# Half of a hybrid decoder layer's output product moved into the attention stage

## The chip, the core and the metric

The kernel runs on one core of one Trainium2 chip. The metric is the device time of one execution in microseconds (us). Three executions took 2920.70, 2930.03 and 2926.86 us; the median is 2926.86 us.

## The reference: what is computed

One layer of a decoder for 544 tokens: a prompt of 512, and 8 sequences with 4 new tokens each that have 2048 past tokens in a paged cache.

```
h = rms_norm(x)
proj = h @ w_in                     # 2048 -> 9 groups of 512 channels (+ 8 forget logits)
y_pool = multi-scale causal means of group 0
y_lru  = gated linear recurrence of groups 1, 2
y_fox  = softmax attention with a decay per head (8 heads of 64), groups 3 to 5
y_sb   = stick-breaking attention (8 heads of 64), groups 6 to 8
y_cat = rms_norm of each group of 512; concatenated to 2048
x = x + y_cat @ w_out               # 2048 x 2048: the output product
x = x + relu(rms_norm(x) @ w_up) ** 2 @ w_down      # 2048 -> 8192 -> 2048
```

All of it is in fp32. x, the cached keys and values, the decays and the recurrent states come in; x, the new keys and values and the states go out. The pool and recurrence outputs are known before attention begins, so their half of the sum over 2048 channels in `y_cat @ w_out` needs nothing of attention.

## The kernel before

Activations lie with channels on the partitions and 544 tokens along the free axis, in two halves of 272. Each engine has its own program, written out by hand in one order; they meet at semaphores. Three stages follow one another, and `end_stage` lets none begin before all five engines have ended the last.

**Input stage.** The input product has 37 output tiles of 128 channels. A dense product in this kernel splits weights and activations in a high and a low part of the type fp32r (`high_part` on ACT, `low_part` on DVE), and takes five matrix instructions for each of 16 blocks k of 128 channels (`products`, L390 and L395), with 1 MB of weights for a tile. In the middle of tiles 29 to 36 TensorE sums the squares of a head pair for the query and key norms (`head_sums`, through `small_product`, L1403); ACT and DVE then finish that norm. The pool and recurrence outputs are finished in this stage; both stay in `proj` until the output stage.

**Attention stage.** It has 32 prompt units i (8 heads by 4 blocks of 128 queries, `h, q = divmod(i, 4)`) and 16 decode units u (8 sequences, FoX and stick-breaking in turn). TensorE's loop over i is what orders the stage. On an even i it begins with `seq_scores(u)` (L1522, queries of sequence b against 2048 cached keys) and `seq_combine(u - 1)`; on an odd i with `seq_turn(u)`. Then come `scores(i, x)` for both kinds of attention (decays L1471, query by key L1472, mask L1474), then `turn` and `weigh` of unit i-1 (transposes L1485, times values L1498). On an odd i follow the small products for the softmax over the split keys, and `seq_weigh(u)`: four page groups c, each of 4 matmuls side by side in the columns of the array (L1563), with the new tokens' values (L1561) ahead of the fourth. ACT and DVE do exponentials, scans and copies in the same order of i. These products are plain fp32; the profile shows each of them as two MATMUL rows.

Cached keys (16 pages of 256 KB for each u) are loaded by SP's queue into `k_ring`, when `d_score` says that the scores of the unit ahead are done. Cached values (16 pages too, 4 for each page group c) are loaded by POOL's queue into `v_ring`, which has a slot for each c: group c of unit u + 1 is loaded when `d_av` says that group c of unit u has been used (L722).

**Output stage.** Four norms, one for each group of y (`NORMY` in `norm_act`, `norm_dve`, `norm_pe`, L518), one behind the other, then 16 output tiles (`multiply_tile`), each added to the residual `x_res`, the second norm, and the MLP, a loop of 16 rounds of the same dense products.

## Time and profile before

| | |
|---|---|
| Profiled execution | 2931.64 us |
| Its span, first to last instruction | 2930.0 us |
| Median of three runs | 2926.86 us |
| Busy in the span: PE, DVE, ACT, POOL | 92%, 44%, 32%, 6% |
| Attention stage with its start | about 512 to 1108 us |
| Norms ahead of the output product | about 1108 to 1155 us |
| Output product | about 1155 to 1348 us |

Times of the trace are microseconds from the first instruction. PE is TensorE's matmuls, PEld its weight loads, DVE VectorE, ACT ScalarE, POOL GpSimd, SP SyncE. The granted clock is a share of 2.4 GHz; it has two levels, 0.5 and 1.0, and a figure between them is a mean over the stretch.

### The profile page before, as it was taken

Reading aid. Unit: us, or ns where it says so; the run is one execution under the profiler, and the core shown is the slowest. Engines: PE = TensorE matmul, PEld = TensorE weight load, DVE = VectorE, ACT = ScalarE, POOL = GpSimd, SP = SyncE. Lnnn points to the kernel's source line nnn. Section 1 sums busy time; section 2 is a strip of 40 time slices with the busy share of each in tenths; the row PEclk is TensorE's granted clock in tenths of the full one; section 3 lists DMA queues with packets and bytes.
Section 4 is the critical chain, followed back from the end, with each engine's and each line's share of the span. In section 5 each row is a group of like instructions: output and inputs, shape, how many; then the busy total and the mean of one; then the engine's idle time right before and its main releaser. Section 6 shows DMA issues by size and latency. Waiting matters only on the chain.

```text
span 2930.0 us, 44015 instructions
## 1 busy us (share of the span) xinstructions
PE 2698.4 (92%) x16970; PEld 2420.6 (83%) x16970; DVE 1292.7 (44%) x1788; ACT 939.7 (32%) x1611; POOL 189.3 (6%) x321
## 2 busy tenths in 40 slices
PE   5999999588888884997999999999999999999999
PEld 4999999244444443997999999999999999999999
DVE  6244432223322325335355445544554455445545
ACT  5244454122222224223233223332332233223323
POOL 0050000322222220000000000000000000000000
PEclk9999999667767766999999999999999999999999
DMA  4283222777767653222222222222222222222222
GB/s 154 88 65 103 85 99 74 238 242 262 257 231 239 230 172 118 87 87 72 87 87 87 85 89 87 87 87 87 87 87 87 87 87 87 87 87 87 87 87 105
DMA packets 104993, 347.74 MB, mean 119 GB/s; under 512 B 29793, under 2 KB 29794, under 8 KB 79602
## 3 DMA queue, kind: packets, MB, share of 16 engines
q1 hardware_dynamic: 84050, 277.45, 28.8%
q0 software_dynamic: 20768, 67.65, 7.1%
q8 instruction: 146, 2.39, 0.3%
q14 instruction: 29, 0.24, 0.0%
HBM read 335.78 MB, written 9.28 MB: 118 GB/s over the span
## 4 chain that ended last, share of the span: by engine, by line
PE 84%; DVE 9%; issue 3%; ACT 2%; DMA 1%; SPq 1%; ACTq 0%; DVEq 0%
PE bank L390 45%; PE bank L395 22%; PE bank L1563 3%; PE bank L1472 2%; PE bank L1522 2%; PE bank L1498 2%; PE bank L1485 1%; PE bank L1474 1%; PE bank L1471 1%; DVE n_tmp L505 1%; DMA w_raw<-weights 1%; DVE sum_tmp L442 1%; DVE w_lo L381 1%; DVE n_tmp L485 1%; DVE x_act L447 1%
## 5 line engine op out<-in xcount | busy, mean ns | idle before, releaser
L390 PE MATMUL bank<-x_act,w_hi 128*128 128x364 f32 (+1 forms) x5616 | 1229.0, 329 | 26.1 <-DVE sum_tmp L442 11.4
L390 PEld LDWEIGHTS bank<-x_act,w_hi 128*128 128x128 f32 x5616 | 897.0, 189 | 31.2 <-DVE sum_tmp L442 13.2
L395 PE MATMUL bank<-x_act,w_lo 128*128 128x272 f32 x3744 | 757.1, 288 | 11.1 <-DVE x_act L447 11.1
L395 PEld LDWEIGHTS bank<-x_act,w_lo 128*128 128x128 f32 x3744 | 651.9, 189 | 20.4 <-DVE x_act L447 18.8
L390 PE MATMUL bank<-hid,w_hi 128*128 128x364 f32 (+1 forms) x3072 | 644.9, 329 | 5.5 <-DVE sum_tmp L442 3.5
L442 DVE TENSOR_TENSOR sum_tmp<-sum_tmp,bank 128x544 f32<-128x544 f32 x336 | 241.9, 720 | 811.0 <-ACT sum_tmp L436 811.0
L390 PEld LDWEIGHTS bank<-hid,w_hi 128*128 128x128 f32 x3072 | 492.6, 188 | 14.5 <-DVE sum_tmp L442 14.5
L435 ACT ACTIVATE sum_tmp<-bank 128x184 f32<-128x184 f32 x336 | 108.8, 324 | 1150.5 <-PE bank L390 1150.5
L381 DVE TENSOR_TENSOR w_lo<-w_raw,w_hi 128x2048 fp32r<-128x2048 f32 x181 | 414.7, 2291 | 85.4 <-ACT w_hi L377 85.4
L395 PE MATMUL bank<-hid,w_lo 128*128 128x272 f32 x2048 | 378.3, 286 | 0.0
L377 ACT ACTIVATE w_hi<-w_raw 128x2048 fp32r<-128x2048 f32 x181 | 346.6, 1915 | 8.7 <-DMA w_raw<-weights 8.7
L395 PEld LDWEIGHTS bank<-hid,w_lo 128*128 128x128 f32 x2048 | 334.6, 188 | 0.0
L1337 DVE TENSOR_TENSOR x_res<-x_res,sum_tmp 128x544 f32<-128x544 f32 x272 | 196.9, 724 | 7.1
L436 ACT ACTIVATE sum_tmp<-bank 128x360 f32<-128x360 f32 x336 | 156.6, 466 | 0.0
L1563 PE MATMUL bank<-v_ring,pt_t 128*32 128x512 f32 x512 | 94.2, 877 | 19.9 <-DVE dstat L1288 14.1
L442 DVE TENSOR_TENSOR proj<-proj,bank 128x544 f32<-128x544 f32 x36 | 26.0, 721 | 195.9 <-ACT proj L436 195.9
L739 ACT ACTIVATE pa<-bank 128x128 f32<-128x128 f32 (+3 forms) x32 | 14.0, 437 | 239.5 <-PE bank L1474 239.5
L722 POOL DMA_DIRECT2D v_ring<-fox_v x128 | 69.0, 539 | 225.7 <-PE bank L1563 143.2
L1563 PEld LDWEIGHTS bank<-v_ring,pt_t 128*32 128x32 f32 x512 | 17.9, 147 | 78.6 <-issue 54.8
L722 POOL DMA_DIRECT2D v_ring<-sb_v x128 | 68.9, 538 | 184.0 <-PE bank L1563 105.0
L1472 PE MATMUL bank<-proj 64*128 64x128 f32 (+3 forms) x128 | 71.4, 646 | 0.0
L518 PE MATMUL bank<-n_tmp,const 128*128 128x272 f32 x24 | 13.0, 697 | 63.2 <-DVE n_tmp L485 63.2
(205 smaller groups left out, 1540.7 us busy)
## 6 DMA issues: line engine op xcount, KB each, us to landing
w_raw<-weights SPq DMA_DIRECT2D x181, 1024.0 KB, 4.9
k_ring<-fox_k SPq DMA_DIRECT2D x128, 256.0 KB, 4.2
v_ring<-fox_v POOLq DMA_DIRECT2D x128, 256.0 KB, 3.7
k_ring<-sb_k SPq DMA_DIRECT2D x128, 256.0 KB, 4.1
v_ring<-sb_v POOLq DMA_DIRECT2D x128, 256.0 KB, 3.8
x_in<-xT SPq DMA_DIRECT2D x4, 1088.0 KB, 9.2
kv_out<-proj SPq DMA_DIRECT2D x4, 1088.0 KB
x_res<-xT SPq DMA_DIRECT2D x4, 1088.0 KB, 12.2
```

The lines of the kernel that those rows point to most:

```text
L377: nc.scalar.activation(w_hi[c0 % 2][:], w_raw[c0 % 2][:], ACT.Copy).then_inc(w_high, 1)
L381: nc.vector.tensor_tensor(w_lo[c0 % 2][:], w_raw[c0 % 2][:], w_hi[c0 % 2][:].bitcast(F32), ALU.subtract).then_inc(w_low, 1)
L390: ins = nc.tensor.matmul(bank[:, base + b, 0:n], hi, row[:, t:t + n], start=begin, stop=end)
L395: ins = nc.tensor.matmul(bank[:, base + b, 0:HALF], lo, row[:, t:t + HALF], start=False, stop=False)
L435: nc.scalar.activation(out[:, :, 0:EXTRA], bank[0:rows, b:b + 2, HALF:SPAN], ACT.Copy)
L436: nc.scalar.activation(out[:, :, EXTRA:], halves(bank[0:rows, b + 2, 0:2 * THIRD]), ACT.Copy).then_inc(extra, 1)
L442: nc.vector.tensor_tensor(out, out, bank[0:rows, b:b + 2, 0:HALF], ALU.add).then_inc(evac, 1)
L722: pool.dma_start(v_ring[:, c, j], cache[bass.ds(page, 1)].rearrange("a p n -> (a p) n")).then_inc(v_loaded[c], 16)
L1337: v.tensor_tensor(x_res[:, t], x_res[:, t], sum_tmp[n % 2][:], ALU.add).then_inc(added, 1)
L1472: mm(s, proj[o:o + HEAD_DIM, (FQ, SQ)[x], h // 2, P * q:P * q + P], proj[o:o + HEAD_DIM, (FK, SK)[x], h // 2, 0:n], start=(x == 1), stop=F ...
L1498: ins = mm(bank[o:o + HEAD_DIM, 3, P * x:P * x + P], v_tok[x][:, j, HEAD_DIM * h:HEAD_DIM * h + HEAD_DIM], (ptf, pts)[x][:, P * j:P * j + ...
L1563: ins = mm(bank[ROWS * j:ROWS * j + ROWS, 6], pt_t[:, c, ROWS * j:ROWS * j + ROWS], v_ring[:, c, j], start=(c == 0), stop=(c == 3))
```

## The change

Of the 16 blocks of channels in the output product, the 8 of pool and recurrence are computed in the attention stage, in plain fp32 and not by the five-fold split:

- **Input stage.** The norms of these two groups are made there: `early_squares` on DVE (7 instructions), a product with ones on TensorE behind tiles 30 and 32, `early_root` on ACT, `early_scale` on DVE.
- **Attention stage.** `early_product(i)` follows the prompt scores of each i: 8 matmuls of 128x272 into PSUM bank 7, for half a tile. `early_sum` on DVE adds it to a half-tile of the residual, which SP loads (`xh`), and SP stores the sum in a DRAM buffer `part`. The weights of a tile (`wo`, 512 KB) are loaded by SP, behind the keys of the next unit.
- **Room for it.** `v_ring` has 3 slots and not 4, used in turn by the page groups of all units. Other PSUM places move, so that bank 7 is free. The decay signs are no table any more (`neg_head` is gone). The loops of SP and POOL over sequences are written out.
- **Order on TensorE.** `scores` takes both kinds of attention at once, with FoX on one half of the array's rows and stick-breaking (another head) on the other half. `seq_shift` and `seq_sum` come sooner, ahead of the first and of the second `weigh`.
- **Output stage.** Two norms and not four; `multiply_pair` computes two output tiles from one chunk of 1 MB, with 8 blocks k each; the residual is read from `part`.

```diff
-C_MLP = C_OUT + 4 * OUT_GROUPS
+C_MLP = C_OUT + 2 * OUT_GROUPS
...
+V_SLOTS, X_SLOTS = 3, 6
...
-    v_ring = r.take("v_ring", [P, 4, 4, D_GROUP])
+    v_ring = r.take("v_ring", [P, V_SLOTS, 4, D_GROUP])
+    wo = [r.take(f"wo{i}", [P, 2 * GT, P]) for i in range(2)]
...
+    def multiply_pair(pe, c0, n, split=None):
+
+        pe.wait_ge(w_low, c0 + 1)
+        hi = w_hi[c0 % 2][:].rearrange("p (m k n) -> p m k n", m=2, k=2 * GT)
+        lo = w_lo[c0 % 2][:].rearrange("p (m k n) -> p m k n", m=2, k=2 * GT)
+        for m in range(2):
+            pe.wait_ge(evac, n + m + 1)
+            for k in range(2 * GT):
+                if split is not None and m == 0:
+                    pe.wait_ge(a_low, split + k + 1)
+                ins = products(tile_of(n + m), hi[:, m, k], lo[:, m, k], x_act[:, k], k == 0, k == 2 * GT - 1)
+                if k % 4 == 3:
+                    ins.then_inc(strips, 1)
...
-    NORMY = [(GT * g, GT) for g in range(4)]
+    NORMY = [(GT * g, GT) for g in range(2)]
...
+        def load_early_weights(t):
+            if t >= 2:
+                sp.wait_ge(wo_done, 2 * t - 2)
+            sp.dma_start(wo[t % 2][:].rearrange("p k n -> p (k n)"), w_early[t]).then_inc(wo_loaded[t % 2], 16)
+
+        def load_residual(i):
+            if i >= X_SLOTS:
+                sp.wait_ge(xh_stored[i % X_SLOTS], 16 * (i // X_SLOTS))
+            sp.dma_start(xh[i % X_SLOTS][:], half(xT, i)).then_inc(xh_loaded[i % X_SLOTS], 16)
+
+        def store_part(i):
+            sp.wait_ge(xh_summed, i + 1)
+            sp.dma_start(half(part, i), xh[i % X_SLOTS][:]).then_inc(xh_stored[i % X_SLOTS], 16)
+
+        load_keys(0)
+        for t in range(2):
+            load_early_weights(t)
+        for i in range(2):
+            load_residual(i)
...
+        for u in range(2 * DEC_BATCH):
+            if u + 1 < 2 * DEC_BATCH:
+                load_keys(u + 1)
+            if u >= 1:
+                store_part(2 * u - 2)
+                store_part(2 * u - 1)
+                if u + 1 < KT:
+                    load_early_weights(u + 1)
+            if u + 1 < KT:
+                load_residual(2 * u + 2)
+                load_residual(2 * u + 3)
+        store_part(UNITS - 2)
+        store_part(UNITS - 1)
...
-            sp.dma_start(x_res[:, 4 * q:4 * q + 4], xT[:, 4 * q:4 * q + 4]).then_inc(xr_in, 16)
+            sp.dma_start(x_res[:, 4 * q:4 * q + 4], part[:, 4 * q:4 * q + 4]).then_inc(xr_in, 16)
...
-                    if j == 0 and not first:
-                        pool.wait_ge(d_av, 8 * b + 4 * x + c - 3)
-                    pool.dma_start(v_ring[:, c, j], cache[bass.ds(page, 1)].rearrange("a p n -> (a p) n")
+                    page = pool.value_load(ids[0:1, PAGES * b + 4 * j + c:PAGES * b + 4 * j + c + 1], min_val=0,
+                                           max_val=POOL_PAGES - 1)
+                    if j == 0 and n >= V_SLOTS:
+                        pool.wait_ge(d_av, n - V_SLOTS + 1)
+                    pool.dma_start(v_ring[:, n % V_SLOTS, j],
+                                   (fox_v, sb_v)[x][bass.ds(page, 1)].rearrange("a p n -> (a p) n")
...
+        def early_root(p):
+            act.wait_ge(y_mm, p + 1)
+            f(halves(y_rs[:]), spare, ACT.Ln, scale=1.0 / D_GROUP, bias=EPS).then_inc(y_ln, 1)
+            act.wait_ge(y_ln, p + 1)
+            f(y_rs[:], y_rs[:], ACT.Exp, scale=-0.5).then_inc(y_root, 1)
...
+        def early_squares(p):
+            y = proj[:, EARLY[p]]
+            if p == 0:
+                dve.wait_ge(spare_read, SPARE["pool", GT - 1] + 1)
+            else:
+                dve.wait_ge(y_normed, GT)
+            dve.wait_ge(lru_y, GT)
+            own.then(v.tensor_tensor(y_sum[:], y[:, 0], y[:, 0], ALU.mult))
+            for t in range(1, GT):
+                own.then(v.tensor_tensor(y_rs[:], y[:, t], y[:, t], ALU.mult))
+                own.wait()
+                ins = v.tensor_tensor(y_sum[:], y_sum[:], y_rs[:], ALU.add)
+                if t < GT - 1:
+                    own.then(ins)
+                    own.wait()
+            ins.then_inc(y_sq, 1)
...
+        def early_sum(i):
+            x = xh[i % X_SLOTS][:]
+            dve.wait_ge(wo_done, i + 1)
+            dve.wait_ge(xh_loaded[i % X_SLOTS], 16 * (i // X_SLOTS + 1))
+            v.tensor_tensor(x, x, bank[:, 7, 0:HALF], ALU.add).then_inc(xh_summed, 1)
...
+            if c in EARLY_AT:
+                pe.wait_ge(y_sq, EARLY_AT.index(c) + 1)
+                pe.wait_ge(head_rs, c - HEAD_AT + 1)
+                for h in range(2):
+                    ins = mm(spare[:, h], ones, y_sum[:, h * HALF:h * HALF + HALF], start=True, stop=True)
+                ins.then_inc(y_mm, 1)
...
-        def scores(i, x):
+        def scores(i):
             h, q = divmod(i, 4)
-            o, n = HEAD_DIM * (h % 2), P * (q + 1)
-            s = bank[:, x, 0:n]
+            n = P * (q + 1)
+            o = [HEAD_DIM * (h % 2), HEAD_DIM * ((h + 1) % 2)]
+            s = [bank[:, x, 0:n] for x in range(2)]
             if i >= 1:
-                pe.wait_ge(*((f_exp, i) if x == 0 else (s_diff, i)))
-            if x == 0:
-                mm(s, neg_head_sb[:, P * h:P * h + P], c_prompt[:, 0:n], start=True, stop=False)
-            mm(s, proj[o:o + HEAD_DIM, (FQ, SQ)[x], h // 2, P * q:P * q + P],
-               proj[o:o + HEAD_DIM, (FK, SK)[x], h // 2, 0:n], start=(x == 1), stop=False)
-            mm(s[:, P * q:n], ident, cc(("fox_mask", "sb_mask")[x], 0, P), start=False, stop=True
-               ).then_inc((f_score, s_score)[x], 1)
+                pe.wait_ge(f_exp, i)
+            mm(s[0], ident[0:HEADS, h:h + 1].to_broadcast([HEADS, P]), c_prompt[:, 0:n], start=True, stop=False)
+            if i >= 1:
+                pe.wait_ge(s_diff, i)
+            for x in range(2):
+                rows = slice(o[x], o[x] + HEAD_DIM)
+                mm(s[x], proj[rows, (FQ, SQ)[x], h // 2, P * q:P * q + P], proj[rows, (FK, SK)[x], h // 2, 0:n],
+                   start=(x == 1), stop=False)
+            for x in range(2):
+                mm(s[x][:, P * q:n], ident, cc(("fox_mask", "sb_mask")[x], 0, P), start=False, stop=True
+                   ).then_inc((f_score, s_score)[x], 1)
...
+        def early_product(i, part_):
+
+            t, h = divmod(i, 2)
+            if part_ == 0:
+                pe.wait_ge(wo_loaded[t % 2], 16 * (t // 2 + 1))
+                if i >= 1:
+                    pe.wait_ge(xh_summed, i)
+            for k in (2 * part_, 2 * part_ + 1):
+                y = proj[:, EARLY[k // GT], k % GT, HALF * h:HALF * h + HALF]
+                ins = mm(bank[:, 7, 0:HALF], wo[t % 2][:, k], y, start=(k == 0), stop=(k == 2 * GT - 1))
+            if part_ == 3:
+                ins.then_inc(wo_done, 1)
...
-                scores(i, 0)
-                scores(i, 1)
+                scores(i)
+                for quarter in range(4):
+                    early_product(i, quarter)
             if i >= 1:
                 turn(i - 1, 0)
+            if i >= 1:
                 turn(i - 1, 1)
-                weigh(i - 1, 0)
             if odd:
                 seq_shift(u)
             if i >= 1:
+                weigh(i - 1, 0)
+            if odd and u % 2 == 0:
+                seq_sum(u)
+            if i >= 1:
                 weigh(i - 1, 1)
             if odd:
-                if u % 2 == 0:
-                    seq_sum(u)
                 seq_weigh(u)
...
-        norm_pe(pe, NORMY, n2_tmp, KT, 1)
-        for t in range(KT):
-            multiply_tile(pe, C_OUT + t, T_OUT + t, split=KT if t == 0 else None)
-        norm_pe(pe, NORM2, n2_tmp, 2 * KT, 5)
+        norm_pe(pe, NORMY, n2_tmp, K_Y, J_Y)
+        for j in range(KT // 2):
+            multiply_pair(pe, C_OUT + j, T_OUT + 2 * j, split=K_Y if j == 0 else None)
```

TensorE in a unit of the last query block (4 blocks of keys, an odd i), before. `pf`, `ps` are probabilities of the unit ahead, `ptf` one of them transposed, `v_tok` the prompt's values:

```order
L1471 MATMUL bank<-c_prompt,neg_head_sb 128x512
L1472 MATMUL bank<-proj 128x512
L1474 MATMUL bank<-const 128x128
L1472 MATMUL bank<-proj 128x512
L1474 MATMUL bank<-const 128x128
L1485 MATMUL bank<-const,pf_108 128x128 x3
L1485 MATMUL bank<-const,ps_112 128x128 x3
L1498 MATMUL bank<-ptf,v_tok_100 64x128 x3
L1542 MATMUL bank<-d_r,dconst 128x1
L1498 MATMUL bank<-pts,v_tok_101 64x128 x3
L1563 MATMUL bank<-v_ring,pt_t 32x512 x12
```

The same place after the change:

```order
L1599 MATMUL bank<-c_prompt,const 128x512
L1604 MATMUL bank<-proj 128x512 x2
L1607 MATMUL bank<-const 128x128 x2
L1716 MATMUL bank<-proj,wo_109 128x272 x8
L1618 MATMUL bank<-const,pf_118 128x128 x3
L1618 MATMUL bank<-const,ps_122 128x128 x3
L1676 MATMUL bank<-d_r,dconst 128x1
L1633 MATMUL bank<-ptf,v_tok_110 64x128 x3
L1633 MATMUL bank<-pts,v_tok_111 64x128 x3
L1695 MATMUL bank<-v_ring,pt_t 32x512 x12
L1693 MATMUL bank<-v_new_115,pt_new 32x512
```

The 8 products with `wo` stand between the scores and the first transposes, the two products of queries and keys (L1604) stand together, and the small product with `d_r` moves ahead of the first product with values. The value product of the cache (L1695) is issued in the same order as before.

POOL's queue at the fourth page group of the first unit (each page is a read of the page number, address arithmetic, an issue), before, with the waits:

```order
L722 DMA v_ring<-fox_v 128x512
L719 TENSOR_LOAD ids
L719 ISA x2
L722 ISA
L722 DMA v_ring<-fox_v 128x512
```

And after:

```order
L795 DMA v_ring<-fox_v 128x512
L791 TENSOR_LOAD ids
L791 ISA x2
L795 ISA [waits d_av]
L795 DMA v_ring<-fox_v 128x512
```

The fourth page group of a unit now waits for `d_av`, which TensorE raises when the first page group of the same unit has been used.

SP's queue at the start of the attention stage, from the last key page of the first unit to the first of the second, before:

```order
L609 ISA x2
L612 ISA
L612 DMA k_ring<-fox_k 128x512
L620 DMA decay<-logit 8x4 [waits lf_rows]
L620 DMA decay<-logit 8x4 x7
L609 TENSOR_LOAD ids
L609 ISA x2
L612 ISA [waits d_score]
L612 DMA k_ring<-sb_k 128x512
```

And after:

```order
L649 DMA k_ring<-fox_k 128x512
L659 DMA wo_108<-w_early 128x1024
L659 DMA wo_109<-w_early 128x1024
L664 DMA xh_58<-xT 128x272
L664 DMA xh_59<-xT 128x272
L679 DMA decay<-logit 8x4 [waits lf_rows]
L679 DMA decay<-logit 8x4 x7
L645 TENSOR_LOAD ids
L645 ISA x2
L649 ISA [waits d_score]
L649 DMA k_ring<-sb_k 128x512
```

Two weight loads of 512 KB and two residual half-tiles stand ahead of the decay rows.

## Rows read from the trace of the kernel before

**Rows 1.** the page: TensorE's busy tenths and granted clock in 40 slices

```profile
PE   5999999588888884997999999999999999999999
...
PEclk9999999667767766999999999999999999999999
```

**Rows 2.** windows by stage: us, PE, PEld, DVE, ACT, POOL busy, granted clock, DMA

```profile
512.00:547.00 35.00, 6.84 (x42) 6.18 (x42) 6.19 (x23) 6.64 (x11) 18.58 (x27) 0.62 0.88 294
547.00:1108.00 561.00, 477.02 (x2343) 230.28 (x2344) 166.10 (x426) 136.73 (x375) 129.59 (x241) 0.70 0.67 226
1108.00:1155.00 47.00, 9.33 (x20) 4.92 (x19) 30.92 (x53) 24.97 (x38) 0.00 (x0) 0.50 0.34 140
1155.00:1348.00 193.00, 191.70 (x1280) 191.40 (x1280) 75.53 (x74) 52.61 (x68) 0.00 (x0) 0.99 0.28 93
```

**Rows 3.** the page's groups: busy us, mean ns, then idle before and its releasers

```profile
L1563 PE MATMUL bank<-v_ring,pt_t 128*32 128x512 f32 x512 | 94.2, 877 | 19.9 <-DVE dstat L1288 14.1
...
L1472 PE MATMUL bank<-proj 64*128 64x128 f32 (+3 forms) x128 | 71.4, 646 | 0.0
```

**Rows 4.** timeline of one value product: start us, us, engine, operation

```profile
889.32 4.23 PE L1563 MATMUL bank<-v_ring,pt_t 128*32 128x512 f32 x24 [1.70 <-DVE dstat L1288]
...
891.02 0.20 PEld L1563 LDWEIGHTS bank<-v_ring,pt_t 128*32 128x32 f32 x4 [0.66 <-issue]
...
891.93 0.54 POOL L722 DMA_DIRECT2D v_ring<-fox_v  x1 [20.70 <-PE bank L1563]
...
893.48 1.04 PE L1561 MATMUL bank<-v_new,pt_new 32*32 32x512 f32 x2
...
895.62 0.54 POOL L722 DMA_DIRECT2D v_ring<-fox_v  x1 [0.69 <-issue]
```

**Rows 5.** DMA issues from 889 to 899 us: KB each, us to landing

```profile
v_ring<-fox_v POOLq DMA_DIRECT2D x6, 256.0 KB, 3.0
```

**Rows 6.** chain of waits: one norm's sum of squares at the full clock

```profile
490.78 0.92 PE bank L1403 x4
```

**Rows 7.** windows of 3 us through a value and a key product

```profile
888.00:891.00 3.00, 1.69 (x8) 0.40 (x12) 1.23 (x4) 0.79 (x2) 0.00 (x0) 0.50 0.00 0
...
894.00:897.00 3.00, 3.00 (x18) 0.96 (x16) 0.69 (x1) 0.00 (x0) 1.13 (x3) 1.00 0.69 191
...
909.00:912.00 3.00, 3.00 (x15) 1.60 (x12) 0.42 (x1) 0.74 (x2) 1.08 (x2) 1.00 1.04 400
912.00:915.00 3.00, 1.46 (x7) 0.77 (x5) 1.53 (x6) 1.84 (x6) 0.00 (x0) 0.63 1.04 408
```

**Rows 8.** timeline behind the attention stage: residual loads, norms, first tile

```profile
1109.68 2.28 SPq L637 DMA_DIRECT2D x_res<-xT  x4
...
1112.65 2.15 PE L518 MATMUL bank<-n_tmp,const 128*128 128x272 f32 x4 [4.21 <-DVE n_tmp L485]
...
1123.07 0.73 DVE L485 TENSOR_TENSOR n_tmp<-n_tmp,n_tmp 128x544 f32<-128x544 f32 x1 [0.24 <-ACT n_tmp L457]
...
1125.86 2.18 PE L518 MATMUL bank<-n_tmp,const 128*128 128x272 f32 x4 [11.06 <-DVE n_tmp L485]
...
1154.80 1.28 PE L390 MATMUL bank<-x_act,w_hi 128*128 128x364 f32 x3 [0.98 <-DVE w_lo L381]
...
1160.85 0.53 DVE L447 TENSOR_TENSOR x_act<-n_tmp,x_act 128x360 fp32r<-128x360 f32 x1
```

**Rows 9.** timeline, output product: ACT behind the last two tiles

```profile
1334.93 0.32 ACT L435 ACTIVATE sum_tmp<-bank 128x184 f32<-128x184 f32 x1 [7.17 <-PE bank L390]
...
1346.80 0.32 ACT L435 ACTIVATE sum_tmp<-bank 128x184 f32<-128x184 f32 x1 [7.17 <-PE bank L390]
```

**Rows 10.** timeline, start of the attention stage

```profile
534.94 5.56 SPq L620 DMA_DIRECT2D decay<-logit  x8
...
546.02 0.58 PE L1457 MATMUL bank<-decay,dconst 128*128 128x2 f32 x2 [27.39 <-DVE decay L1191]
```

**Rows 11.** timeline of the input stage, end of tile 29

```profile
417.57 0.78 DVE L1140 SCALAR_TENSOR_TENSOR proj<-proj,derived,rs_tmp 128x544 f32<-128x544 f32 x1 [4.68 <-ACT rs_tmp L739]
...
420.93 0.32 ACT L435 ACTIVATE proj<-bank 128x184 f32<-128x184 f32 x1 [3.39 <-PE bank L390]
```

More of the change, by code:

```diff
@@ L125, in build_step @@
     top = r.take("top", [1, P])
+    r.end += 4096
+    xh = [r.take(f"xh{i}", [P, HALF]) for i in range(X_SLOTS - 1)]
     r = Region(A_RAW, A_PROJ)
@@ L165, in build_step @@
     rs_tmp = r.take("rs_tmp", [P, TOK])
+    y_sum = r.take("y_sum", [P, TOK])
+    y_rs = r.take("y_rs", [P, TOK])
     r = Region(A_RAW, A_PROJ)
@@ L315, in build_step @@
     f_y, s_y = sem("f_y"), sem("s_y")
+    y_sq = sem("y_sq")
+    y_mm = sem("y_mm")
+    y_ln = sem("y_ln")
+    y_root = sem("y_root")
+    y_normed = sem("y_normed")
+    wo_loaded = [sem(f"wo_loaded{i}") for i in range(2)]
+    wo_done = sem("wo_done")
+    xh_loaded = [sem(f"xh_loaded{i}") for i in range(X_SLOTS)]
+    xh_summed = sem("xh_summed")
+    xh_stored = [sem(f"xh_stored{i}") for i in range(X_SLOTS)]
     k_loaded = [sem(f"k_loaded{j}") for j in range(4)]
@@ L916, in seq_logs @@
             own.then(f(d_l[:, 0:SEQ], bank[:, 4], ACT.Abs))
-            own.then(f(d_l[:, SEQ:], bank[:, 7, 0:NEW], ACT.Abs))
+            own.then(f(d_l[:, SEQ:], bank[:, 5, 0:NEW], ACT.Abs))
             own.wait()
@@ L1141, in head_scale, with early_scale @@
                                    ).then_inc(head_norm, 1)
+        def early_squares(p):
[14 more added lines that the diff above has]
+            ins.then_inc(y_sq, 1)
+        def early_scale(p):
+            y = proj[:, EARLY[p]]
+            dve.wait_ge(y_root, p + 1)
+            for t in range(GT):
+                v.scalar_tensor_tensor(out=y[:, t], in0=y[:, t], scalar=pcol("out_g", GT * p + t), in1=y_rs[:],
+                                       op0=ALU.mult, op1=ALU.mult).then_inc(y_normed, 1)
         for c in range(C_OUT):
@@ L1401, in small_product @@
                 pe.wait_ge(*((spare_read, n) if use[0] != "head" or use[1] == 0 else (head_rs, use[1])))
+            if use[0] == "head":
+                past = sum(at_ < HEAD_AT + use[1] for at_ in EARLY_AT)
+                if past:
+                    pe.wait_ge(y_ln, past)
             for h in range(2):
@@ L1700 @@
     mlp.append(down[FF_CHUNKS - 1])
-    weights = np.concatenate([logits, tiles(heads), tiles(a["w_out"][0])] + mlp)
+    w_out = a["w_out"][0]
+    late = tiles(w_out[2 * D_GROUP:]).reshape(KT // 2, 2, P, CHUNK // 2).transpose(0, 2, 1, 3).reshape(-1, P, CHUNK)
+    weights = np.concatenate([logits, tiles(heads), late] + mlp)
     def cols(v):
```

133 lines of the change are left out of this document (73 added, 60 removed).

## The prediction

> **What bounds the kernel now.** I began with the slices of the page [rows 1]: TensorE is busy nine tenths or more nearly everywhere, except from slice 8 to slice 16, which is the attention stage with its start and what follows it. The reader is to see that its granted clock is low in just that stage. The windows by stage give sizes [rows 2]: attention runs 561 us with TensorE busy 477 us at a clock of 0.70, the norms behind it take 47 us of which TensorE works 9, and the output product is full (191.7 of 193 us) at the full clock. So TensorE's instruction stream bounds attention and output product, and work moved from the second to the first is no gain by itself: the stage that takes it has 84 us of idle, cut in many waits like the 1.70 us of [rows 4], inside a chain of short products. The groups of the page name those waits [rows 3], and the timeline of one value product [rows 4] shows how close the value loads are to it. I then looked for the price of plain fp32 at both clocks [rows 6, 8] and for what the clock does around dense stretches [rows 7].
>
> **Output product: about -93.5 us.** Two tiles of 16 blocks end 11.87 us apart [rows 9]. Half the blocks go, 16 x 11.87 / 2 = 95 us. DVE was busy 75.5 us and ACT 52.6 in the 193 of this stage [rows 2], and some of that goes too, so both still fit in the 97 that are left, and TensorE bounds it. The first half-tile can't end before the second norm's last block, 6.6 us after its start (1154.80 to 1161.38), and one block more [rows 8]: +1.5 us.
>
> **Norms of y: -26 us.** The second norm's product follows the first's by 13.2 us (1112.65 and 1125.86), with TensorE idle for 11.06 of them [rows 8]; there are four norms in this chain, and two go, 2 x 13.2.
>
> **Input stage: +7 us.** The two norms come here twice, behind tiles 30 and 32. DVE begins the seven squares and sums after the head's scaling, as at 418.35 us in a tile that ends about 420.7 [rows 11]; seven at 0.73 us [rows 8] end at 423.5, and TensorE waits behind its tile for them, 2.8 us. The four product rows take 0.92 us [rows 6]. Twice 3.7 is 7. ACT's root and DVE's scaling (four at 0.78 us, 3.1) lie beside the next tile. Without that cover they would cost some 4 us each time; I keep 5 to 15 us.
>
> **Start of attention: +4 us.** SP's decay rows (5.56 us of issue, from 534.94) end the wait of 27 us that TensorE has until 546.02 [rows 10]. Four issues now stand ahead of them in the same queue; four residual loads take 2.28 us to issue [rows 8], and 1.3 MB more must land. 2 to 7 us.
>
> **Early products: +116 us at the full clock, 232 at the half.** 32 blocks of 8 products, each two rows: 512 rows with 272 columns. The same shape takes 0.92 us for 4 rows at the full clock [rows 6] and 2.15 us with the pipeline's end, 1.81 without, at the half clock [rows 8], so 0.227 and 0.453 us a row. They fill no wait: the waits of the stage come after a transpose, a scan or a scale that starts later than the block. DVE, busy 166 of 561 us, gets one more sum of 272 columns in each unit, and SP's new loads and stores add 17 MB to 127 (226 GB/s for 561 us, at a DMA share of 0.67) [rows 2]; I cost both at nothing.
>
> **The clock: 0, between -70 and +58.** A mean of 0.70 with two levels means that 0.60 of the 561 us run at 1.2 GHz, about 286 us of busy time. If all of it ran at the full clock, up to 143 us would come back; but many short rows hang on weight loads, so I take half, 70 us, as the most. The other end is half of the early rows at the half clock, 116 / 2 = 58 us. The windows show both forces [rows 7]: dense products lift the clock from 0.50 to 1.00 between 888 and 894, and the transposes and short waits drop it again by 912. The early blocks are such dense stretches in every unit; the new wait below is the contrary. I let them cancel.
>
> The Trainium skill ("TensorE: Matmul & The Clock Gate", Part 1) says that the throttled state is the default and that activity releases it. Its advice against idle gaps fits the fall at 912; by the rule alone the early blocks would lift the clock and the sum would be 70 us lower, which is the second rival.
>
> **Scores side by side: -25 us, between 0 and -36.** The two query-by-key products of a unit now use different halves of the array's rows. These rows are busy 71.4 us in all [rows 3]; if one lies wholly beside the other, half goes. The nearest thing in the trace are the four column parts of the value product, where 24 rows of 0.43 to 0.85 us take 4.23 us [rows 4]: fully side by side: 6 rounds, and not 24. I take two thirds, nearer to it than to nothing. The Trainium skill ("TensorE: Matmul & The Clock Gate", Part 3) has products in different row groups run at once, at a few ns between starts; by that alone it would be -36 and the sum 11 us lower. No row of this trace has two row groups.
>
> The new order of shift and sum I cost at nothing (-5 to +5): the scale that releases the value product [rows 3] hangs on DVE's scans of the same unit, which still wait for the first product with values.
>
> **The value ring: +83 us.** This is the term that decides. With three slots the fourth page group of a unit can be fetched only when its first has been used. Before, in [rows 4], the first page group's rows end at 891.02; POOL's first issue follows at 891.93, the fourth at 895.62, and a load lands 3.0 us after its issue [rows 5], 898.6. TensorE wants the fourth group at 893.48, where the new tokens' product stands. So it would wait 5.1 us, in each of 16 units: 82, and I take 83 for units in which the middle groups run at the full clock (1.7 us, by the first group's 1.70 at the half clock, and not 2.5). Behind the waiting matmul stands all of TensorE's queue: the next unit's key scores, the combination, the scores; DVE and ACT wait for them. There is nothing to cover it, since the wait is inside one chain. Bounds: with the middle groups at the half clock (3.4 us) 4.3 us, and 6.0 at the full clock: 69 to 96 us.
>
> **Sum.** 7 + 4 + 116 + 0 - 25 + 83 - 26 - 93.5 = +65.5 us. On the profiled execution's 2931.64 us that is 2997; it is 4.8 us above the median of 2926.86, so I say 2992.
>
> **Rivals.**
> - *The fourth group is no wait* (faster). If the loads landed before 893.5, or POOL issued far sooner, the 83 us are away: 2909. Against it: POOL's issues are 1.23 us apart, and three intervals alone are longer than the 2.5 us to the fourth group [rows 4]. Chance 0.08.
> - *The clock stays up* (no change, or a little faster). The dense blocks hold it through the tails of units, and 70 us come back: 2922. For it: there is now such a block every 23 us. Against it: a wait of 5 us in the middle of the densest stretch, where 3 us with TensorE busy 1.46 were enough for a fall [rows 7]. Chance 0.14, half of it under 2918.
> - *The early blocks meet a low clock* (slower still). Half of their rows at 1.2 GHz, 58 us: 3050. For it: the transposes and scans ahead of them run at 0.50 in half of the units, and the new waits end in them. Chance 0.13.
> - *Queue of SP late* (slower). Keys, stores, weights and residuals in one queue; if a unit's keys came 3 us late, 48 us: 3040. Against it: 16 pages at 1.23 us, POOL's spacing, are 20 us in a pair of units of 46. Chance 0.03.
>
> **Numbers.** The forecast has 0.62, with a range of its own from 2945 to 3040. For the range of 8 in 10 I leave out half of the high-clock case, the first rival and the end of the low-clock case: 2930 to 3050. What a measurement can tell from no change is 0.3%, 9 us. Slower: 0.62 + 0.13 + 0.03, 0.78. Same: 0.07, half of the second rival. Faster: 0.15, the other half and the first.
>
> **What would show it.** The rows of the fourth page group and of the new tokens' value product should start some 7.7 us behind the end of the first group, with an idle time of 4 to 6 us released by the DMA into `v_ring`, 16 times; if that idle time isn't there, the main step is wrong. The attention stage should be about 735 us long. Early rows should be 0.23 us apart in dense blocks, and the granted clock of the stage near 0.70; over 0.85 speaks for the second rival, under 0.62 for the third. The two products of L1604 should overlap. The output product should take 97 to 100 us, the norms ahead of it 21 to 23, and tiles 30 and 32 should be followed by 3 to 4 us without dense work.

## The result, and the profile after

| | before | after |
|---|---|---|
| Median (4 runs each) | 2926.22 us | 2995.66 us |
| Lowest, highest | 2920.7, 2930.03 us | 2990.55, 3004.84 us |
| Span of the profiled execution | 2930.0 us | 2994.0 us |

The changed kernel takes 1.0242 times as long, 95% interval 1.0212 to 1.0272: 69 us more. The forecast was 2992 us. One execution of the experiment with three slots and no weight loads took 4460.03 us at a mean granted clock of 0.55 and is left out of its median.

Where the time went can be read by cutting both traces at the same four places. Each mark is one row: the first decay product (546.02 before, 554.39 after), the end of the last value product (1108.43 and 1292.43), the first product of the first output tile, and the product of the last norm.

| Stretch | before | after | moved | predicted |
|---|---|---|---|---|
| up to the first decay product | 546.0 | 554.4 | +8.4 | +11 |
| attention stage | 562.4 | 738.0 | +175.6 | +174 |
| norms of y | 46.4 | 20.2 | -26.1 | -26 |
| output product with its norm | 195.7 | 102.0 | -93.7 | -93.5 |
| everything behind | 1579.5 | 1579.4 | 0 | 0 |

The first row is the least certain. TensorE's last work ahead of the first decay product ends at 518.6 us before and at 523.0 after, but in the other runs with the after kernel's input stage, which the experiments below do not edit, it ends anywhere from 522.6 to 532.4.

The windows by stage of the kernel after, cut like those of [rows 2] (us, PE, PEld, DVE, ACT, POOL busy, granted clock, DMA share, GB/s):

```profile
515.00:555.00 40.00, 6.68 (x50) 5.40 (x48) 6.57 (x22) 6.87 (x13) 16.80 (x23) 0.65 0.85 299
555.00:1290.00 735.00, 558.76 (x2848) 299.05 (x2848) 177.75 (x458) 139.22 (x375) 131.04 (x244) 0.79 0.65 195
1290.00:1316.00 26.00, 9.63 (x30) 7.27 (x30) 16.75 (x27) 13.61 (x20) 0.00 (x0) 0.50 0.70 278
1316.00:1412.00 96.00, 94.88 (x629) 94.57 (x628) 53.48 (x62) 36.65 (x57) 0.00 (x0) 0.99 0.27 93
```

In the second row the reader is to see two things that pull apart. TensorE idles 176 us of the stage, where it was 84; and the clock rose from 0.70 to 0.79. The slices of the page show both, against [rows 1]: sevens in place of eights in TensorE's row, and eights in its clock.

```profile
PE   5999999477787777778899999999999999999999
...
PEclk9999999687888877879999999999999999999999
```

The idle time has one large new owner. These are the groups of TensorE's waits in the stage (us in total, times, longest):

```profile
PE bank L1693 <- DMA v_ring<-sb_v: 42.8, 8, 6.2
PE bank L1693 <- DMA v_ring<-fox_v: 37.2, 8, 5.2
PE bank L1666 <- ACT d_p L810: 23.0, 8, 2.9
PE bank L1618 <- DVE ptf L1320: 20.7, 31, 0.9
PE bank L1695 <- DVE dstat L1397: 19.5, 8, 2.5
PE bank L1684 <- DVE dstat L1384: 16.2, 8, 2.1
```

L1693 is the new tokens' value product, ahead of the fourth page group: 16 waits, 80.0 us, 5.0 on average (4.2 to 6.2). The timeline of one of them, to be held against [rows 4] (start us, us, engine, operation, idle before):

```profile
946.74 4.38 PE L1695 MATMUL bank<-v_ring,pt_t 128*32 128x512 f32 x24 [0.36 <-DVE dstat L1393]
956.03 1.91 PE L1693 MATMUL bank<-v_new,pt_new 32*32 32x512 f32 x2 [4.91 <-DMA v_ring<-fox_v]
957.87 1.94 PE L1695 MATMUL bank<-v_ring,pt_t 128*32 128x512 f32 x8
...
960.75 5.04 PE L1657 MATMUL bank<-k_ring,q_pad 128*32 128x512 f32 x29
```

and POOL's issues beside it:

```profile
949.36 0.54 POOL L795 DMA_DIRECT2D v_ring<-fox_v  x1 [24.96 <-PE bank L1695]
950.51 0.54 POOL L795 DMA_DIRECT2D v_ring<-fox_v  x1 [0.60 <-issue]
951.65 0.54 POOL L795 DMA_DIRECT2D v_ring<-fox_v  x1 [0.61 <-issue]
952.80 0.54 POOL L795 DMA_DIRECT2D v_ring<-fox_v  x1 [0.61 <-issue]
```

The three groups on hand are used up at 951.12. The fourth load is issued at 952.80, and TensorE goes on 3.2 us later, at 956.03. What follows the wait is slower as well: L1693 takes 1.91 us here and 1.04 in [rows 4]. Windows of 3 us show why (columns as above):

```profile
949.00:952.00 3.00, 2.13 (x16) 0.32 (x8) 0.00 (x0) 0.00 (x0) 1.42 (x3) 0.83 0.31 87
952.00:955.00 3.00, 0.00 (x0) 0.00 (x0) 0.00 (x0) 0.00 (x0) 1.26 (x3) 0.74 0.77 225
955.00:958.00 3.00, 1.97 (x6) 0.30 (x10) 0.00 (x0) 0.00 (x0) 1.37 (x3) 0.50 0.81 242
958.00:961.00 3.00, 3.00 (x24) 1.18 (x27) 0.69 (x1) 0.00 (x0) 1.31 (x3) 0.50 0.66 187
961.00:964.00 3.00, 3.00 (x20) 1.27 (x16) 0.00 (x0) 0.00 (x0) 1.61 (x3) 0.55 0.73 238
964.00:967.00 3.00, 3.00 (x26) 1.69 (x19) 0.00 (x0) 1.13 (x3) 1.17 (x3) 1.00 0.85 232
```

The granted clock falls while TensorE stands, and it is back to 1.00 only about 963.7, some 7.7 us after work began again. All of L1693, the fourth group and most of the next unit's key scores ran at 1.2 GHz; L1693 took 1.91 us in all 16 units. Groups of instructions over the stage sum that up (busy us, mean ns, idle before):

```profile
L1716 PE MATMUL bank<-proj,wo 128*128 128x272 f32 x512 | 132.9, 416 | 0.0
L1657 PE MATMUL bank<-k_ring,q_pad 128*32 128x512 f32 x512 | 83.3, 795 | 0.0
L1604 PE MATMUL bank<-proj 64*128 64x128 f32 (+3 forms) x128 | 33.5, 606 | 0.0
L1693 PE MATMUL bank<-v_new,pt_new 32*32 32x512 f32 x32 | 30.6, 1056 | 80.0 <-DMA v_ring<-sb_v 42.8 <-DMA v_ring<-fox_v 37.2
```

The key scores were 61.2 us before and the new tokens' product 17.0; they are 83.3 and 30.6, with the same instructions. The query-by-key rows went the other way, from 71.4 [rows 3] to 33.5. The form 64x512 by itself shows that this is overlap and not clock: its mean is 1138 ns in both kernels, and its 32 rows keep TensorE busy 33.2 us before and 16.6 after.

```profile
L1472 PE MATMUL bank<-proj 64*128 64x512 f32 x32 | 33.2, 1138 | 0.0
```

```profile
L1604 PE MATMUL bank<-proj 64*128 64x512 f32 x32 | 16.6, 1138 | 0.0
```

### The profile page after: what moved, and what is told of

Same layout as the page of the kernel before. It is cut to its first block, busy times and chain, and to the rows that moved or that the text cites. A ratio compares the mean times of both kernels' runs of the same rounds, so it can differ in the third digit from the quotient of the medians.

```text
span 2994.0 us, 43512 instructions
## 1 busy us (share of the span) xinstructions
PE 2685.8 (90%) x16842; PEld 2395.5 (80%) x16842; DVE 1282.4 (43%) x1802; ACT 922.7 (31%) x1591; POOL 188.9 (6%) x320
## 4 chain that ended last, share of the span: by engine, by line
PE 80%; DVE 8%; issue 5%; DMA 3%; ACT 2%; SPq 1%; POOLq 1%; POOL 0%; ACTq 0%; DVEq 0%
PE bank L409 42%; PE bank L414 20%; PE bank L1716 4%; PE bank L1657 3%; PE bank L1695 2%; PE bank L1633 1%; PE bank L1604 1%; PE bank L1599 1%; PE bank L1693 1%; DVE sum_tmp L475 1%; DMA w_raw<-weights 1%; DVE n_tmp L538 1%; DMA v_ring<-sb_v 1%; DVE w_lo L400 1%; PE bank L1618 1%
## 5 line engine op out<-in xcount | busy, mean ns | idle before, releaser
L409 PE MATMUL bank<-x_act,w_hi 128*128 128x364 f32 (+1 forms) x5232 | 1146.6, 330 | 26.0 <-DVE sum_tmp L475 11.3
L409 PEld LDWEIGHTS bank<-x_act,w_hi 128*128 128x128 f32 x5232 | 837.8, 189 | 31.4 <-DVE sum_tmp L475 13.1
L414 PE MATMUL bank<-x_act,w_lo 128*128 128x272 f32 x3488 | 705.3, 289 | 11.0 <-DVE x_act L480 10.9
L414 PEld LDWEIGHTS bank<-x_act,w_lo 128*128 128x128 f32 x3488 | 607.1, 190 | 20.3 <-DVE x_act L480 18.7
L400 DVE TENSOR_TENSOR w_lo<-w_raw,w_hi 128x2048 fp32r<-128x2048 f32 x173 | 396.3, 2291 | 70.4 <-ACT w_hi L396 69.8
L396 ACT ACTIVATE w_hi<-w_raw 128x2048 fp32r<-128x2048 f32 x173 | 331.3, 1915 | 5.7 <-DMA w_raw<-weights 5.7
L1716 PE MATMUL bank<-proj,wo 128*128 128x272 f32 x512 | 132.9, 416 | 0.0
L1716 PEld LDWEIGHTS bank<-proj,wo 128*128 128x128 f32 x512 | 102.6, 206 | 20.8
L1695 PE MATMUL bank<-v_ring,pt_t 128*32 128x512 f32 x512 | 92.0, 854 | 22.4 <-DVE dstat L1397 19.5
L1693 PE MATMUL bank<-v_new,pt_new 32*32 32x512 f32 x32 | 30.6, 1056 | 80.0 <-DMA v_ring<-sb_v 42.8
L1402 DVE TENSOR_TENSOR o_own<-bank,dconst 128x512 f32<-128x512 f32 x16 | 11.1, 692 | 198.0 <-PE bank L1695 198.0
```

The source lines that it names most:

```text
L396: nc.scalar.activation(w_hi[c0 % 2][:], w_raw[c0 % 2][:], ACT.Copy).then_inc(w_high, 1)
L400: nc.vector.tensor_tensor(w_lo[c0 % 2][:], w_raw[c0 % 2][:], w_hi[c0 % 2][:].bitcast(F32), ALU.subtract).then_inc(w_low, 1)
L409: ins = nc.tensor.matmul(bank[:, base + b, 0:n], hi, row[:, t:t + n], start=begin, stop=end)
L414: ins = nc.tensor.matmul(bank[:, base + b, 0:HALF], lo, row[:, t:t + HALF], start=False, stop=False)
L1695: ins = mm(bank[ROWS * j:ROWS * j + ROWS, 6], pt_t[:, c, ROWS * j:ROWS * j + ROWS], v_ring[:, (4 * u + c) % V_SLOTS, j], start=(c == 0), s ...
L1716: ins = mm(bank[:, 7, 0:HALF], wo[t % 2][:, k], y, start=(k == 0), stop=(k == 2 * GT - 1))
```

## The experiments

The theory: the loss is the value ring's, by waits, and the early products' own time; the clock's gains and losses cancel. The rivals: the ring costs more than its waits, since the clock falls in them; the weight loads and not the ring delay TensorE; the early blocks are cheaper than their rows, because they lift the clock. Ratios are to runs of the kernel before on the same chip.

**The ring alone, in the kernel before.** Of the change only this, and POOL's loop written out. The slot of a group, which was `c`, is now `n % 3` with `n = 4 * u + c`.

```diff
-    v_ring = r.take("v_ring", [P, 4, 4, D_GROUP])
+    v_ring = r.take("v_ring", [P, 3, 4, D_GROUP])
...
-                        pool.wait_ge(d_av, 8 * b + 4 * x + c - 3)
+                        pool.wait_ge(d_av, n - 3 + 1)
```

> The kernel before, and of the change only the value ring: three slots in turn for the page groups instead of four, and POOL's loop written out. If the ring is what costs (my theory): TensorE waits for the fourth page group in each of the 16 decode units, 4.3 to 6 us each, and the products behind each wait run in part at the half clock; 2926 + 16 x 5 to 6.5 = 3006 to 3030 us. The rival, that the early products and not the ring made the waits (their weights and residuals compete for the queues, or their time pushes the loads): no new wait here, 2920 to 2935 us.

Measured: 3046.88 us, ratio 1.043 (1.0408 to 1.0451), some 125 us slower. The waits are where they should be and as long, 71.6 us in 16:

```profile
PE bank L1562 <- DMA v_ring<-sb_v: 36.8, 8, 5.3
...
PE bank L1562 <- DMA v_ring<-fox_v: 34.8, 8, 5.1
```

But the stage grew by 119 us, from 562.4 to 681.0, with the clock at 0.67. Value rows went from 94.2 to 108.3 us, key scores from 61.2 to 84.1, the new tokens' product from 17.0 to 30.5. So the waits are real, and they are only some 60% of what a short ring costs. The expectation of 3006 to 3030 us, which had little beside the waits, missed. That the loop is written out is no rival: in the next pair it is written out with four slots too, and no wait for `v_ring` is left.

**The same question in the kernel after.** Four slots don't fit beside the early weights. So both kernels of this pair leave the weight loads out and take `v_tok` in place of `w_out` in the early products (that part of the output is another one); they differ in the slots alone.

```diff
-V_SLOTS, X_SLOTS = 3, 6
+V_SLOTS, X_SLOTS = 4, 6
```

> The changed kernel without the loads of early weights: the early products multiply with the prompt's value tiles, which lie in SBUF, so that half of the output product is replaced by a product with other numbers, of the same shapes. Three slots in the value ring. It is the control of the run with four slots. If the weight loads (8 MB in SP's queue) are hidden, as I costed them: 2990 to 3000 us, with 80 us of waits for the fourth page group. If these loads delay value pages: the waits fall by some us and the time to 2975 or less.

> As the control with three slots and no early weight loads (early products with the prompt's value tiles in place of the weights), but four slots in the value ring: the fetch of the fourth page group is ahead of time again. If the ring is the main step: the 80 us of waits go, and some 20 to 35 us more, because the key scores behind the wait run at the full clock again: 2880 to 2915 us, under the kernel before. If another wait takes the place of this one (keys, or the scale): 2950 to 2995 us. If only the wait itself goes and the clock stays: 2910 to 2920.

Measured: with three slots 2993.92 us, 1.025 (1.0226 to 1.0275), the same as the kernel after, with a stage as long (738.2 us), so inside the stage the weight loads are hidden and the stand-in weights change nothing. At its start they are not: the wait of 31.4 us ahead of the first decay product is 27.0 without them. With four slots 2862.6 us, 0.9796 (0.9778 to 0.9813): the ring is worth 131 us, and without it the change would have been a gain of about 2%. The expectation of 2880 to 2915 us was too high. Waits for `v_ring` are gone (80.7 before), the clock is 0.85, and the rows behind the wait shrink to what they were in the kernel before. Groups with three slots, then with four:

```profile
L1656 PE MATMUL bank<-k_ring,q_pad 128*32 128x512 f32 x512 | 82.1, 783 | 0.0
...
L1692 PE MATMUL bank<-v_new,pt_new 32*32 32x512 f32 x32 | 30.5, 1055 | 80.7 <-DMA v_ring<-sb_v 43.4 <-DMA v_ring<-fox_v 37.3
```

```profile
L1656 PE MATMUL bank<-k_ring,q_pad 128*32 128x512 f32 x512 | 60.7, 604 | 0.0
...
L1692 PE MATMUL bank<-v_new,pt_new 32*32 32x512 f32 x32 | 17.4, 625 | 0.0
```

The windows from the first decay product to the last value product agree, with equal instructions: busy 560.97 us of 738.24 with three slots, 514.72 of 609.48 with four. Of the 129 us between them 83 are idle time, and 46 are the same rows taking longer at a lower clock.

```profile
554.10:1292.34 738.24, 560.97 (x2858) 300.69 (x2858) 178.12 (x459) 139.24 (x375) 130.87 (x244) 0.79 0.62 185
```

```profile
549.80:1159.28 609.48, 514.72 (x2858) 287.02 (x2858) 178.11 (x459) 139.13 (x375) 130.11 (x243) 0.85 0.68 223
```

**Both scores in the same rows.** The stick-breaking product takes the same head as the other, so both use one half of the array's rows; ACT's copy of the result (`prompt_out`, not shown) follows.

```diff
-            o = [HEAD_DIM * (h % 2), HEAD_DIM * ((h + 1) % 2)]
+            o = [HEAD_DIM * (h % 2), HEAD_DIM * (h % 2)]
...
-            if x == 1:
-                h ^= 1
```

> The changed kernel, but FoX and stick-breaking take the same head again, so that the two query-by-key products of a unit lie on the same half of the array's rows; all else, the order included, is the change's. If the two halves really work side by side: the rows of the query-by-key products are busy some 67 us and not 33.5, and the time is 3020 to 3035 us. If their overlap is worth nothing on the path: 2990 to 3000 us.

Measured: 3029.61 us, 1.0361 (1.0343 to 1.0379), 34 us above the kernel after and as expected. The rows account for less of it than the 67 us that were expected of them: L1604 is busy 57.4 us and not 33.5, which is 24 us. In the profiled executions the stage is 33 us longer; the waits for `v_ring` (85.7 us, from 80.0) are 6 of the other 9. The Trainium skill ("TensorE: Matmul & The Clock Gate", Part 3) has products in different row groups run at once; the trace agrees, in plain fp32 too.

**The early products nearly gone.** Seven of the eight matmuls of each block are left out, and with them most of that half of the output product; loads, sums, stores and ring stay.

```diff
-            for k in (2 * part_, 2 * part_ + 1):
+            for k in ((0,) if part_ == 0 else ()):
```

> The changed kernel with one of the eight matmuls of each early block, the rest left out (seven eighths of the early half of the output product are not computed); loads, sums and stores stay. If the blocks cost their own time and no more: 2996 - 7/8 of 133 us busy = 2880 us. If they also held the clock up for the rows around them, it comes back less: 2895 to 2930 us, with a granted clock in the stage below 0.79. If they filled waits: 2930 or more.

Measured: 2924.69 us, 0.9994 (0.9982 to 1.0005), 71 us below the kernel after. The rows that went were 109 us of TensorE's time:

```profile
PE bank L1693 <- DMA v_ring<-fox_v: 55.5, 8, 7.7
PE bank L1693 <- DMA v_ring<-sb_v: 35.4, 8, 4.6
```

```profile
L1695 PE MATMUL bank<-v_ring,pt_t 128*32 128x512 f32 x512 | 102.2, 941 | 20.2 <-DVE dstat L1397 17.5 <-DVE dstat L1393 2.7
...
L1716 PE MATMUL bank<-proj,wo 128*128 128x272 f32 x64 | 23.9, 461 | 0.0
```

From mark to mark the stage fell from 738.0 to 657.3 us, by 81 us, in the profiled executions; the medians differ by 71, as the profiled one entered the stage 7 us later. So of the 109 us that went, 28 came back. 18 of them are rows: without the blocks the stage's clock is 0.74 and not 0.79, the value rows take 102.2 us and not 92.0, and the prompt's value products and transposes 8 more. The other 10 are idle time, nearly all in the ring's waits, 90.8 us and not 80.0, and these have another cause. Only the `fox_v` waits grew. In them TensorE goes on 4.8 to 6.5 us after the fourth issue (3.0 to 3.5 in the kernel after), and SP issues a unit's stores, residuals and weights at just that time, where the kernel after has them ahead of the value product (942.7 us for the wait at 956.03):

```profile
1154.20 1.86 SPq L668 DMA_DIRECT2D part<-xh  x2
1156.10 0.45 SPq L659 DMA_DIRECT2D wo<-w_early  x1
1157.73 0.54 POOL L795 DMA_DIRECT2D v_ring<-fox_v  x1 [0.61 <-issue]
1164.23 1.91 PE L1693 MATMUL bank<-v_new,pt_new 32*32 32x512 f32 x2 [7.70 <-DMA v_ring<-fox_v]
```

That these transfers delay the pages is read from their times; no run moves them. All eight matmuls of a block cost, by 8/7 of 71 to 81, some 81 to 92 us for the 32 blocks, and not the 116 of the forecast or the 133 of their own rows.

**A block into the gap.** If TensorE waits 5 us for the fourth group and a block takes 4 us, the block belongs there. The odd iteration's block is moved from behind the scores to between the third and the fourth group.

```diff
             for c in range(4):
+                if c == 3:
+                    for quarter in range(4):
+                        early_product(2 * u + 1, quarter)
                 pe.wait_ge(v_loaded[c], 64 * (u + 1))
...
-                for quarter in range(4):
-                    early_product(i, quarter)
+                if not odd:
+                    for quarter in range(4):
+                        early_product(i, quarter)
```

> The changed kernel with the early block of the odd units moved: it stands between the third and the fourth page group of the value product, in the wait for the ring, instead of behind the scores. The block is 3.6 us, the wait 5.0. If the wait is a fixed time from the end of the first page group (my theory): 16 x 3.6 = 58 us less, and 15 to 30 us for the clock, which has no pause to fall in: 2905 to 2940 us. If the loads come later by as much, because something else releases them: 2985 to 3000 us.

Measured: 2893.52 us, 0.9891 (0.9874 to 0.9907), 102 us below the kernel after, better than expected. The waits fell from 80 to 11 us and the clock rose to 0.85; the stage has 74 us less of idle time and 38 less of busy time; the key scores took 61.0 us. The 16 blocks are the same work: they turned from a cost into the cover of the wait.

**The other block too.** The even iteration's block goes to the iteration's end, ahead of the transposes that wait for ACT (L1666, 23.0 us).

```diff
             if odd:
                 seq_weigh(u)
+            elif i < UNITS:
+                for quarter in range(4):
+                    early_product(i, quarter)
```

> As the kernel with the odd units' block in the ring's wait, and the even units' block moved as well, to the end of the unit, ahead of the transposes of the decode probabilities, where TensorE waits 2.8 us in 8 units for ACT's exponential. If the wait is covered: 8 x 2.8 = 22 us less than the kernel with the odd block alone, 2885 to 2920 us. If the exponential and its scans hang on the unit's own products and start no sooner against the block, the block hides them; if DVE's sum of the early product, now at the head of its next unit, holds it up, the time is equal or longer.

Measured: 2852.48 us, 0.9755 (0.9734 to 0.9776). It computes all that the kernel before does and is 2.4% faster than it, 4.8% faster than the kernel after, and well under the expected 2885 to 2920 us. The wait of L1666 is gone from the trace; new waits of 8.3 us for ACT's `pts` stand at L1633, and the waits for `v_ring` are 14.8 us in all. Against the kernel with the odd block alone the stage is 48 us shorter, 35 of it the same rows at a higher clock and the rest idle time. The place of [rows 4], in this kernel:

```profile
974.32 5.35 PE L1698 MATMUL bank<-v_ring,pt_t 128*32 128x512 f32 x24 [2.44 <-DVE dstat L1397]
979.59 4.26 PE L1719 MATMUL bank<-proj,wo 128*128 128x272 f32 x16
984.02 1.04 PE L1696 MATMUL bank<-v_new,pt_new 32*32 32x512 f32 x2 [0.17 <-DMA v_ring<-sb_v]
```

and the stage's window:

```profile
561.00:1139.00 578.00, 488.24 (x2858) 274.64 (x2858) 178.44 (x460) 135.13 (x376) 130.90 (x244) 0.92 0.78 248
```

Against the stage of the kernel after, which is 160 us longer, 73 us of TensorE's busy time (561.3 from mark to mark) went with no instruction less, by a clock of 0.92; the rest is idle time. The 64x512 scores, in every fourth iteration, show it best: they took 16.6 us after and take 9.0 here.

**What the ring still costs there.** The same order with four slots; as in the pair above the early products read `v_tok` and the weights are not loaded.

> both_blocks_late with four value slots instead of three; as in ring4_no_weight_loads, the early products read v_tok in the place of w_out and the weights are not loaded, so that the slots fit: the first half of the output product's contribution is not the right one, the time is. What is left of the ring's cost: both_blocks_late still waits 14.8 us in 15 waits for v_ring. If the wait alone is the price, 2836 to 2840. If a pause costs again as much through the clock, as it did between ring3_no_weight_loads and ring4_no_weight_loads (134 us for 80 us of waits), 2822 to 2832; but the clock of the stage is already 0.917, so this can give at most a few us. A rival: the block in front of the fourth page group delays the next unit's key loads and scores without need once the ring is free; then it stays at 2845 to 2855. I expect 2834.

Measured: 2821.92 us, 0.9629 (0.9612 to 0.9645), 31 us below both_blocks_late and more than I expected. In the profiled executions the stage is 13.4 us shorter (577.6 and 564.2), no more than the waits of 14.8 that went, at a clock that is no higher (0.90). It begins 5.5 us sooner, and that is not the ring's: the wait for the first decay product is 32.0 us with the weight loads and 27.4 without them, and there is no run of this order with three slots and without the loads. The last 10 us lie between the medians and the profiled executions: that of both_blocks_late was its fastest, 2840.3 us, 12 us under its median, and that of the kernel with four slots 2 us under. So some 13 to 26 us are left for the ring; more exactly these runs do not tell.

**The order of sum and weigh.** In its early place L1684 waits 16.2 us, where the kernel before had 3.9. It is put back behind the second weigh, in the kernel after and in both_blocks_late.

```diff
-            if odd and u % 2 == 0:
-                seq_sum(u)
             if i >= 1:
                 weigh(i - 1, 1)
+            if odd and u % 2 == 0:
+                seq_sum(u)
```

> The kernel after, with the matmul of seq_sum (L1684) back behind the second weigh of the iteration, directly ahead of seq_weigh, where it stood in the kernel before. Two theories. (A) The new order cost something: L1684 waits 16.2 us (8 times 2.0) for DVE's d_part because it now stands one weigh (about 0.9 us) earlier; back in its old place that wait falls by about 8 times 0.9 to some 9 us, but L1695 then waits longer for the scale behind it; if the whole wait was new, up to 12 us come back. (B) The order is neutral, as predicted (-5 to +5): DVE's chain from d_weight to the scale sets the time, and what L1684 waits less L1633 or L1695 waits more. Expected by A: 2984 to 2991. By B: 2991 to 3001. I hold B: 2996.

> both_blocks_late with seq_sum moved back behind the second weigh, as in sum_late. By the theory that the order is neutral: 2852, within 6 us. By the theory that the early position costs its 16 us of wait: 2838 to 2846.

Measured: 3004.76 us, 1.025 (1.0234 to 1.0266), and 2849.92 us, 0.973 (0.9712 to 0.9748); neither ratio differs from its partner's by more than the intervals. The first time lies above the 2991 to 3001 of theory B, by the start and not by the order: in the profiled executions the stage, 739.5 us, is 1.5 longer than the kernel after's and begins 10.6 us later. The waits show why:

```profile
PE bank L1633 <- DVE proj L1326: 14.6, 31, 0.5
PE bank L1684 <- DVE dstat L1384: 9.2, 8, 1.2
PE bank L1695 <- DVE dstat L1393: 5.8, 8, 0.7
```

L1684 waits 7.0 us less, L1633 3.7 more (10.9 before the edit) and L1695 2.9 more (2.9 before it). The wait is handed on, since DVE's chain to the scale ends when it ends.

## Why the prediction was right

The mechanism it named decides, and the time came out 4 us off. Most of its marks were met: the stage at 738 us (735 said), 16 waits of 5.0 us released by the DMA into `v_ring`, the fourth group 7.6 us behind the end of the first (7.7 said), L1604's pair overlapping. Some were not: the clock is 0.79 where it said near 0.70, the norms took 20.2 us and not 21 to 23, and in every fourth block the early rows are 0.33 us apart. Term by term it was less good than its sum. With the measured prices in place of the forecast ones, the ring is +129, the early blocks +81 to 92, the scores side by side -34, output product and norms -120, input stage and start +8: +65 to +76, beside the measured +69. Three errors, +46, about -30 and -9, nearly cancel, and that is luck.

- **Output product and norms** (-93.5, -26): -93.7 and -26.1. Both were read off whole stages that TensorE bounds, or off a chain that is cut out twice; such terms carry over.
- **Input stage and start** (+7, +4): +4.4 to the last work ahead of the first decay product and +4.0 in the wait for it, 27.4 to 31.4 us. The second is shown by the runs without weight loads, where that wait is 27.0. The first is no firmer than the spread of 10 us given above; what can be read directly is the wait for the seven squares, 2.64 us twice, for 2.8 said, and the product behind it, which holds TensorE 1.6 us and not 0.92.

```profile
431.55 2.18 PE L1562 MATMUL bank<-y_sum,const 128*128 128x272 f32 x4 [2.64 <-DVE y_sum L1235]
```

- **Value ring** (+83, bounds 69 to 96): the wait was sized well, 80.0 us. Its cost was not: 129 to 131 us between three and four slots, above the bounds. I had priced what the fall of the clock behind the wait does in another term, the clock's, and called that 0. A wait inside dense work cost its length and then the slow rows behind it, here 46 us for 83.
- **Early products** (+116): 132.9 us of rows. A block of 16 rows takes 3.83 us at the full clock, but 5.21 in every fourth (as at 984.78), behind the long scores at the half clock: the third rival, in a quarter of the blocks. Their net price is 81 to 92 us, because they lift the clock for other rows, and because without them SP's transfers meet the value pages.
- **The clock** (0, between -70 and +58): the ring's waits cost 46 us of slower rows, and the early rows at the half clock 17 (132.9 less 116). Against that, the blocks save 18 us of other rows, and the prompt's value products and transposes take 37 less than before, of which 8 are among these 18. So some 63 us stand against 47. That they nearly cancelled was luck of this order of work, not a rule: with the blocks in the gap the same instructions run at 0.92. The Trainium skill ("TensorE: Matmul & The Clock Gate", Part 1) has activity release the throttle and advises against idle gaps. The runs agree with both halves: with the blocks the stage's clock is 0.79 and not 0.74, without the ring's waits 0.85 and not 0.79. The second rival rested on the first half alone and failed.
- **Side by side** (-25, 0 to -36): -34 by the run, of which 24 are in the rows of L1604; the upper end held.
- **Order of shift and sum** (-5 to +5): neutral, by sum_late, though it takes L1684's wait from 9.2 us to 16.2. That this wait was only 3.9 in the kernel before has another reason, which was not looked for.

One gain was not foreseen. The prompt's value products (L1498, now L1633) fell from 75.1 to 49.7 us and the transposes ahead of them (L1485, now L1618) from 41.8 to 29.8. It is the clock again: the median row of both fell from about 421 to 273 ns, and eight rows of the value product take 1.09 us at the full clock in both kernels. With seven eighths of the blocks left out L1633 is still at 53.8 and L1618 at 33.7, so the blocks give only 8 of these 37 us. The rest came with the other edits in that stage, and which of them holds the clock up there was not told apart.

## What to carry to other kernels

When a buffer ring loses a slot, work out when the next load can be issued and land against when its consumer wants it, and price the pause twice: its length, and the rows behind it if they run at half clock, as they did here. Filler work has a place where it is free. Look for the wait that a transfer ends and put the block there; here moving 16 blocks by a few instructions turned a loss of 2.4% into a gain, with the same instructions. And a long wait that a reorder makes says little until the waits next to it are added up.

## What the runs showed of the hardware

- In a pause of 4.9 us (951.12 to 956.03) the granted clock fell to 0.50, and full clock came back about 7.7 us after TensorE began again, though it was busy throughout. The 16 products behind such pauses all took 1.91 us, for 1.04 at the full clock.
- Two plain fp32 products over 64 rows of the array each, in different halves, overlap fully: 32 rows of 64x512 in 16.6 us, each row still 1.14 us long. One behind the other they took 33.2 us (kernel before), and in one half with all else as after 30.2.
- POOL's spacing of issues was 1.15 us here (949.36 to 952.80 for three), and the last of four loads released TensorE 3.2 us after its issue (3.0 to landing in [rows 5]). From these two, the 0.9 us from the end of the first group to POOL's first issue, and the 2.7 us that the middle groups take, the ring's wait of 4.9 us comes out. It is no constant: where SP's transfers ran at the same time, the release came 4.8 to 6.5 us after the issue.
